# Hidden-row transposes one chunk earlier in the expert loop of an encoder layer

## The edit

In each engine's program the work on the hidden rows is moved forward by one chunk: the transposes from behind chunk q = 1 to behind chunk q = 0, both splits from q = 2 to q = 1, and VectorE's `scatter_index` from q = 3 to q = 2. The making of the hidden rows stays at q = 0. No instruction is added or removed.

```diff
 # ScalarE
-                    if q == 2 and what == GATE and before:
+                    if q == 1 and what == GATE and before:
                         hidden_split(e - 1, 1 - n, hs_hi, hpT[:])
-                    if q == 2 and what == DOWN_OF_LAST and last:
+                    if q == 1 and what == DOWN_OF_LAST and last:
                         hidden_split(e, 1 - n, xs_hi[0], xpT[:, :, 0:CAP_P])
...
 # VectorE
-                    if q == 2 and what == GATE and before:
+                    if q == 1 and what == GATE and before:
                         hidden_split(e - 1, hs_hi, hs_lo)
-                    if q == 2 and what == DOWN_OF_LAST and last:
+                    if q == 1 and what == DOWN_OF_LAST and last:
                         hidden_split(e, xs_hi[0], xs_lo[0])
...
-                    if q == 3 and what == GATE and before:
+                    if q == 2 and what == GATE and before:
                         scatter_index(e - 1)
...
 # TensorE
-                    if q == 1 and what == GATE and before:
+                    if q == 0 and what == GATE and before:
                         hidden_rows(e - 1, 1 - n, g)
-                    if q == 1 and what == DOWN_OF_LAST and last:
+                    if q == 0 and what == DOWN_OF_LAST and last:
                         hidden_rows(e, 1 - n, g)
```

## What the kernel has to compute

```python
def expert_choice_ffn(h, w_router, w_gate, w_up, w_down):
    ...
    aff = jax.nn.softmax((t @ w_router).astype(jnp.float32), axis=-1)
    gate, idx = lax.top_k(aff.T, cap)
    xe = jnp.take(t, idx, axis=0)
    hid = jax.nn.silu(jnp.einsum("ecd,edf->ecf", xe, w_gate)) * jnp.einsum("ecd,edf->ecf", xe, w_up)
    ye = jnp.einsum("ecf,efd->ecd", hid, w_down) * gate[..., None].astype(h.dtype)
    out = jnp.zeros_like(t).at[idx.reshape(-1)].add(ye.reshape(-1, D))
```

## Where the time went without the edit

| | before |
|---|---|
| time, median of 3 executions | 2334.58 us (2333.63 to 2335.57) |
| the profiled execution's own time | 2334.58 us |
| its span | 2332.6 us |
| TensorE busy (PE) | 2235.7 us, 96% |
| VectorE busy (DVE) | 1084.5 us, 46% |
| ScalarE busy (ACT) | 910.0 us, 39% |
| GpSimd busy (POOL) | 462.6 us, 20% |
| granted TensorE clock, mean | 0.985 of full |

### Profiler output for the unedited kernel

One profiled execution on the slowest core, in us unless ns is written; L12 is line 12 of the kernel. 1 busy time (PEld: TensorE's weight loads), 2 busy tenths in 40 slices (PEclk: granted clock), 3 DMA queues, 4 the chain that ended last, 5 costly groups with the idle time before them and its releaser, 6 DMA issues. The chain is left out here.

```text
span 2332.6 us, 34121 instructions
## 1 busy us (share of the span) xinstructions
PE 2235.7 (96%) x13633; PEld 1771.1 (76%) x13633; DVE 1084.5 (46%) x1478; ACT 910.0 (39%) x1428; POOL 462.6 (20%) x296
## 2 busy tenths in 40 slices
PE   7999999999999999999999999969999999999997
PEld 5877666666788888888887878857777776777775
DVE  5444445444532332000016453585656664666564
ACT  6433343435510001211112123336556555665563
POOL 0011110111300000000000001423444454444442
PEclk9999999999999999999999999979999999999999
DMA  6300000001011111222326556556888887887875
GB/s 194 113 28 20 27 28 19 19 19 55 1 46 36 36 38 57 82 81 84 97 69 200 167 198 208 173 198 235 284 313 294 303 296 273 315 310 278 304 293 167
DMA packets 192902, 347.37 MB, mean 149 GB/s; under 512 B 12928, under 2 KB 124288, under 8 KB 192256
## 3 DMA queue, kind: packets, MB, share of 16 engines
q1 hardware_dynamic: 181792, 314.02, 38.6%
q0 software_dynamic: 10368, 31.46, 4.8%
q10 hardware_dynamic: 608, 0.00, 0.0%
HBM read 302.46 MB, written 42.99 MB: 148 GB/s over the span
## 5 line engine op out<-in xcount | busy, mean ns | idle before, releaser
L2421 DVE TENSOR_TENSOR elo<-eraw,ehi 128x2048 fp32r<-128x2048 f32 x142 | 381.0, 2687 | 264.8 <-ACT ehi L2352 264.6
L2352 ACT ACTIVATE ehi<-eraw 128x2048 fp32r<-128x2048 f32 x189 | 362.5, 1918 | 208.7 <-DMA eraw<-in_w_eg 110.6
L2327 POOL TENSOR_TENSOR elo<-eraw,ehi 128x2048 fp32r<-128x2048 f32 x47 | 217.3, 4623 | 285.3 <-ACT ehi L2352 285.2
L2583 PE MATMUL bank_pair<-ehi,xs_hi 128*128 128x512 f32 x528 | 212.3, 402 | 4.1 <-issue 3.2
L2584 PE MATMUL bank_pair<-ehi,xs_lo 128*128 128x512 f32 x528 | 206.9, 392 | 0.0
L2585 PE MATMUL bank_pair<-elo,xs_hi 128*128 128x512 f32 x528 | 206.8, 392 | 0.0
L1401 PE MATMUL bank_pair<-hT_hi,whi 128*128 128x512 f32 (+1 forms) x576 | 204.0, 354 | 1.2 <-PEq L1191 1.2
L1402 PE MATMUL bank_pair<-hT_lo,whi 128*128 128x512 f32 (+1 forms) x576 | 204.0, 354 | 0.0
L1403 PE MATMUL bank_pair<-hT_hi,wlo 128*128 128x512 f32 (+1 forms) x576 | 203.7, 354 | 0.0
L981 PE MATMUL bank_pair<-hT_hi,whi 128*128 128x512 f32 (+1 forms) x528 | 201.9, 382 | 0.0
L982 PE MATMUL bank_pair<-hT_lo,whi 128*128 128x512 f32 (+1 forms) x528 | 189.0, 358 | 0.0
(11 more groups left out here) (309 smaller groups left out, 4377.1 us busy)
## 6 DMA issues: line engine op xcount, KB each, us to landing
eraw<-in_w_eg SPq DMA_DIRECT2D x64, 1024.0 KB, 9.4
eraw<-in_w_eu SPq DMA_DIRECT2D x64, 1024.0 KB, 8.3
eraw<-in_w_ed SPq DMA_DIRECT2D x64, 1024.0 KB, 8.4
raw<-in_w_in SPq DMA_DIRECT2D x64, 512.0 KB, 4.2
scratch_g<-sig SPq DMA_DIRECT2D x24, 640.0 KB, 3.4
sig<-scratch_g SPq DMA_DIRECT2D x24, 512.0 KB, 3.6
wbr<-in_w_bc SPq DMA_DIRECT2D x16, 384.0 KB, 4.4
xt<-in_x SPq DMA_DIRECT2D x10, 512.0 KB, 4.2
```

The source lines that it names most:

```text
L2327: nc.gpsimd.tensor_tensor(elo[s][:], eraw[r][:], ehi[s][:].bitcast(F32), ALU.subtract).then_inc(e_lo_p, 1)
L2352: nc.scalar.activation(ehi[s][:], eraw[r][:], ACT.Copy).then_inc(e_hi, 1)
L2421: nc.vector.tensor_tensor(elo[s][:], eraw[r][:], ehi[s][:].bitcast(F32), ALU.subtract).then_inc(e_lo_d, 1)
L2583: nc.tensor.matmul(out, still_hi[:, k, :], ehi[s][:, kk, cols], start=(k == 0), stop=False)
```

## Measured

Change in run time: +1.5%.

| | before | after |
|---|---|---|
| time, median (4 executions each) | 2334.11 us | 2368.37 us (2368.14 to 2376.01) |
| ratio, 95% interval | 1 | 1.0154 [1.0133, 1.0175] |
| the profiled execution's own time | 2334.58 us | 2370.22 us |
| its span | 2332.6 us | 2368.3 us |
| mean granted TensorE clock | 0.985 | 0.979 |

The kernel is slower by 1.5%, some 34 us. The page shows it only faintly: the busy times are nearly those of before (VectorE 1084.5, ScalarE 910.0, GpSimd 462.6 us there).

A forecast was written before the change was run, and what follows sets the result against it. The prediction took TensorE to bound the expert stage. About 25 us of waits plus 0.2 us per expert for restarting made 28 us; less 6 us, on 2334.11 us before, it forecast 2356 us, range 2341 to 2366 us.

The forecast's parts named there:

- What bounds the stage: Expert stage: TensorE bounds it, with 3.9 us of waits from 1600 us to the end, so gaps there add time.
- Moving the splits earns nothing: Copies and subtractions reading the transposes, one chunk earlier: nothing waits for them, so their earlier start earns nothing.
- The waits: TensorE behind each gate phase's first chunk: 0.6 to 2.5 us per expert, almost nothing in first and last, about 25 us.
- the restart: TensorE's pipeline restarting in each expert: perhaps 0.2 us per expert, bringing the sum to 28 us.
- the expert it worked out: Gate phase from 1649.73 us: TensorE reaches the last two transposes 3.15 us early, eight others fill about 1.0, some 2.1 lost.
- The 2.5 us at the top: Upper end of the loss forecast per expert on TensorE, 0.6 to 2.5 us, read as in the expert worked out.
- the 6 us taken off: Credit: a longer phase gives loads more time and the late ehi copy may move forward relative to TensorE; 6 us less.
- The other side: Loads catch up, VectorE always ready after the first chunk: 2334 us, or 2329 if ScalarE is relieved; within 0.2%: 0.10, faster: 0.04.

## Review

### Why the prediction had the direction right and the size too low

**The main cause is shown.** The change makes TensorE, which bounds this stage, ask for each expert's hidden rows after the first chunk of the gate phase, and VectorE has them only later: 14 waits for `hidden`, 26.7 us in all, out of a loss of some 34 us. VectorE is late because its program has a subtraction first that makes low parts of weights (`elo`), and the high parts that this one needs (`ehi`, ScalarE) wait for a weight load. With the transposes alone moved the kernel took 2366.3 us against 2335.0 us before. With everything moved except the transposes it took 2333.9 us. With the whole change, and the hidden rows made ahead of that subtraction, it took 2333.0 us and no wait for `hidden` was left.

**What bounds the stage: right.** The prediction read from 3.9 us of waits in 730 us that a gap on TensorE would be added to the time. Each expert has a gate, a down and an up phase, here measured from one block of prompt matmuls to the next. The up and down phases, which hold no transposes of hidden rows, kept their 14.69 or 15.59 us within 0.02 us, and only the gate phases grew.

**Moving the splits earns nothing: right.** The prediction said that nothing waits for the copies and subtractions behind the transposes, so that their earlier start earns nothing. With the splits alone moved the ratio was 1.000 [0.999, 1.0009].

**The waits: right in sum, in part by luck.** It said that VectorE stands in an `elo` subtraction whose `ehi` had waited for a weight load, and that TensorE would lose 0.6 to 2.5 us per expert, 25 us in all plus 0.2 us each for the restart. The waits were 26.7 us. A further 0.31 us went at each of them (ten phases at full clock are longer than before by the wait and 0.28 to 0.37 us), 31.0 us together against the forecast 28. For the expert it worked out it gave 2.1 us of wait, and 1.99 us were measured. But it placed the wait ahead of the last two transposes, with the first eight made meanwhile. In the trace TensorE stood ahead of all ten, since the first ones need the first half of the same rows. The size came out because that half was ready some 0.9 us before the last rows, about as long as the 1.0 us that the eight transposes take. The 2.5 us at the top were too low as well. In one expert VectorE had begun the hidden rows 5.73 us after the phase's start already before the change, for which the same reading gives 3.5 us of wait; there 4.27 us were measured.

**The first step that missed is the 6 us taken off.** The prediction assumed that a longer phase would let the loads, and with them VectorE, catch up. They did not: over 15 experts VectorE began the hidden rows 3.9 us on average after the gate phase's start before the change and 4.1 us after it. In the expert worked out, whose phase started at 1649.73 us before and at 1648.22 us after, the two rows are

```profile
1654.06 1.28 DVE L2436 TENSOR_TENSOR hidden<-bank_pair,silu_gate 128x512 f32<-128x512 f32 x2
...
1652.39 1.28 DVE L2436 TENSOR_TENSOR hidden<-bank_pair,silu_gate 128x512 f32<-128x512 f32 x2
```

or 4.33 and 4.17 us. The loads of the gate's weights are issued when the up phase ahead of it starts, and the third of them is what `ehi` waits for:

```profile
1634.70 13.51 DMA eraw<-in_w_eg
1648.21 0.02 issue
1648.23 1.92 ACT ehi L2352
```

This piece of the chain of the kernel after shows that load landing 13.51 us after its issue. The time added lies in the gate phase; between issue and need lies only the up phase, whose length didn't change. A phase that is longer elsewhere gives this load nothing. Without this step the forecast would have been 2362 us, still 6 us short.

**The second is a term that was not in the sum: the clock.** Four gate phases lost a further 7.2 us, worked out as their length less the undisturbed 15.82 us, the wait and 0.31 us. In them the granted clock fell to 0.50 at a wait of 2.0 to 4.3 us. The Trainium skill, "TensorE: Matmul & The Clock Gate", section "What's actually happening", says that the array's clock is at 1.2 GHz when the engine is idle, that activity brings it to 2.4 GHz, and that it was seen at nothing in between. The trace agrees: in steps of 2 us the clock read 0.50 or 1.00, with other values only where it changed within the step, and the matmuls behind the wait of 2.75 us started 0.43 us apart, against 0.23 us at full clock. Not every wait brought it: phases with waits of 2.53 and 2.23 us ran at 1.00, and so did one with 2.88 us when the transposes alone were moved. When the waits were filled with useless transposes, ten filled phases with less than 1 us of wait left ran at full clock, and the one with 2.54 us left did not; but that kernel's time, 2364.3 us, was too close to the 2368.4 us of the whole change and the 2366.3 us of the transposes alone to confirm the 7 us.

**The sum again.** The forecast was 22 us over the kernel before. The waits and the restart add 3.0 us to it, the credit that was not there 6 us and the clock 7.2 us, which makes 38.2 us; 2.5 us less at the stage's start and end leave the 35.7 us between the two spans.

**The other side did not happen.** The strongest case for no change was that VectorE would be ready after the first chunk, as it was in the last expert. It was so there, where the phase that holds the transposes grew by 0.01 us, and in the one phase in which the expert loop turns and TensorE itself stands for 3.2 us; in the other 14 it was not.

### What to carry to other kernels

An engine that shows no waits may still have consumers placed exactly one step behind the point where their data is ready; before moving one forward, read when its producer ended, for every turn of the loop, and subtract. A producer in an in-order engine is as late as whatever stands ahead of it in the program, here a subtraction that waited through two engines for a transfer; putting the short, urgent operation first removed the whole loss without delaying the subtraction, since it filled a gap. It gained nothing over the kernel before, though (ratio 0.9992 [0.9983, 1.0002]). A credit for "the rest will catch up" needs a row that shows the lengthened stretch lying between an issue and its need.

### What the runs showed of the hardware beyond the forecast

After the change, four of the twelve gate phases with waits of 1.4 us or more saw the clock fall to 1.2 GHz; their mean clocks were 0.91, 0.92, 0.92 and 0.84, from which the low clock lasted an estimated 3 to 7 us in each. With the transposes alone moved it was three of twelve. The length of the wait alone doesn't tell them apart: one of 1.99 us had the low clock and ones of 2.53 and 2.88 us did not. The wait of 3.2 us at the loop's turn, in dense work too, left its phase at a mean clock of 0.92 before the change, 0.84 after it, and 1.00 with the transposes alone moved. What decides it no run here shows.

The longest wait, 4.27 us, had a second cause. From its timeline:

```profile
1841.99 4.59 POOL L2327 TENSOR_TENSOR elo<-eraw,ehi 128x2048 fp32r<-128x2048 f32 x1 [7.23 <-ACT ehi L2352]
...
1845.19 3.53 DVE L2421 TENSOR_TENSOR elo<-eraw,ehi 128x2048 fp32r<-128x2048 f32 x1 [6.69 <-ACT ehi L2352]
```

VectorE's subtraction started 3.00 us into the phase, against 1.96 us in the expert worked out above, and took 3.53 us instead of 2.29 us, while GpSimd was in its own until 1846.58 us. The 1.04 and 1.24 us together are the difference to the 1.99 us of wait there. The Trainium skill, "SBUF — State Buffer", section "Who interferes with whom", says that the pair of ports that the two engines share is an exclusive lock, and that a VectorE instruction with two inputs in SBUF contends with a GpSimd instruction that reads SBUF. The trace agrees: from 1846.58 us on, 2.14 us are left, about one undisturbed subtraction. It is so in all 36 subtractions of VectorE that overlap one of GpSimd in the expert loop after the change. Each ends 2.14 to 2.18 us after GpSimd's, however long it took, and GpSimd's own take 4.56 to 4.63 us with or without the overlap.
